# One more expert weight tile held ahead, finer asks for the second couple's tiles, and a gather cut in two

**Profile.** One profiled execution on the slowest core, in us unless ns is written; L12 is line 12 of the kernel. 1 busy time (PEld: TensorE's weight loads), 2 busy tenths in 40 slices (PEclk: granted clock), 3 DMA queues, 4 the chain that ended last, 5 costly groups with the idle time before them and its releaser, 6 DMA issues.

```text
span 1236.4 us, 14479 instructions
## 1 busy us (share of the span) xinstructions
PE 1126.8 (91%) x5725; PEld 590.5 (48%) x5725; DVE 392.5 (32%) x830; ACT 194.2 (16%) x417; POOL 14.8 (1%) x27
## 2 busy tenths in 40 slices
PE   6999999999998998989898989898988989898997
PEld 5878899888333343434243433433343434342432
DVE  6486783534613030303030303122130303030424
ACT  3115423003111010102020201011010101010102
POOL 0110000000000000000000000000000000000000
PEclk8889999999999999999999999999999999999999
DMA  9995653785999999999999999999999999999995
GB/s 360 323 309 203 214 171 102 272 328 217 400 377 430 416 431 432 430 430 431 431 431 431 429 431 431 432 430 430 431 431 432 431 430 430 431 431 430 425 419 234
DMA packets 71066, 467.05 MB, mean 378 GB/s; under 512 B 8532, under 2 KB 33416, under 8 KB 45560
## 3 DMA queue, kind: packets, MB, share of 16 engines
q1 hardware_dynamic: 68384, 460.11, 90.2%
q0 software_dynamic: 1616, 6.23, 1.4%
q10 hardware_dynamic: 1032, 0.23, 0.1%
HBM read 463.93 MB, written 2.62 MB: 377 GB/s over the span
## 4 chain that ended last, share of the span: by engine, by line
PE 72%; DMA 25%; DVE 1%; issue 1%; SPq 1%; ACT 1%; DVEq 0%; ACTq 0%
DMA raw_b<-in_w_mlp_dram 23%; PE ps L1897 21%; PE ps L1919 18%; PE ps L1618 8%; PE ps L1877 5%; PE ps L1870 3%; PE ps L1929 3%; PE ps L1763 2%; PE ps L1629 2%; PE ps L1773 2%; DMA raw_ring<-in_w_ada_dram 2%; PE ps L1716 1%; PE ps L1614 1%; PE ps L1553 1%; SPq L474 1%
## 5 line engine op out<-in xcount | busy, mean ns | idle before, releaser
L1897 PE MATMUL ps<-raw_b,xs 128*64 128x512 f32 x1200 | 334.4, 607 | 32.7 <-DMA raw_b<-in_w_mlp_dram 32.7
L1897 PE MATMUL ps<-raw_ring,xs 128*64 128x512 f32 x816 | 263.3, 632 | 48.5 <-DMA raw_ring<-in_w_mlp_dram 24.8
L1919 PE MATMUL ps<-raw_ring,act 128*64 128x512 f32 x720 | 212.5, 595 | 2.0 <-DVE act L1379 2.0
L1897 PEld LDWEIGHTS ps<-raw_b,xs 128*64 128x64 f32 x1200 | 110.3, 140 | 170.6 <-issue 170.6
L1897 PEld LDWEIGHTS ps<-raw_ring,xs 128*64 128x64 f32 x816 | 86.8, 145 | 201.4 <-issue 201.4
L1395 DVE COPY hs_lin<-ps 128x512 f32<-128x512 f32 x16 | 11.1, 691 | 536.2 <-PE ps L1897 536.2
L1919 PEld LDWEIGHTS ps<-raw_ring,act 128*64 128x64 f32 x720 | 64.8, 137 | 134.9 <-issue 132.2
L1919 PE MATMUL ps<-raw_b,act 128*64 128x512 f32 x304 | 120.4, 595 | 0.0
L1618 PE MATMUL ps<-hT,raw_ring 128*128 128x256 f32 x480 | 105.5, 380 | 0.0
L1618 PEld LDWEIGHTS ps<-hT,raw_ring 128*128 128x128 f32 x480 | 90.6, 190 | 12.8 <-issue 0.9
L836 ACT ACTIVATE h<-ps 128x512 f32<-128x512 f32 x16 | 9.6, 597 | 483.6 <-PE ps L1897 483.6
(11 more groups left out here) (315 smaller groups left out, 871.4 us busy)
## 6 DMA issues: line engine op xcount, KB each, us to landing
raw_b<-in_w_mlp_dram SPq DMA_DIRECT2D x89, 2048.0 KB, 18.0
raw_ring<-in_w_mlp_dram SPq DMA_DIRECT2D x87, 2048.0 KB, 15.6
raw_ring<-in_w_ada_dram SPq DMA_DIRECT2D x24, 1024.0 KB, 9.7
raw_ring<-in_w_in_dram SPq DMA_DIRECT2D x20, 1024.0 KB, 7.1
raw_ring<-in_w_mlp_dram SPq DMA_DIRECT2D x15, 1024.0 KB, 10.5
raw_b<-in_w_mlp_dram SPq DMA_DIRECT2D x5, 1024.0 KB, 11.5
raw_b<-in_w_mlp_dram SPq DMA_DIRECT2D x10, 512.0 KB, 14.8
raw_ring<-in_w_out_dram SPq DMA_DIRECT2D x4, 1024.0 KB, 8.3
```

Source lines behind the costliest of these rows:

```text
L1897: last = mm(ps[64 * ab:64 * ab + 64, nb, :], xs[:, 2 * i + j, SLOTS * ab:SLOTS * ab + SLOTS], expert_slot(slot_of(g, i, ab))[:, 2 * FF * j ...
L1919: last = mm(ps[64 * ab:64 * ab + 64, 4 + nb, :], act[:, 4 * i + j, SLOTS * ab:SLOTS * ab + SLOTS], expert_slot(slot_of(g, W1_TILES + i, ab ...
```

**Old kernel.**

| what | value |
|---|---|
| time, median of 3 runs | 1240.57 us (1238.81 to 1242.39) |
| the profiled execution: its time, its span | 1238.3 us, 1236.4 us |
| PE busy | 1126.8 us (91%) |
| DVE, ACT busy | 392.5 us (32%), 194.2 us (16%) |
| DMA packets | 467.05 MB, mean 378 GB/s over the span |
| granted TensorE clock, mean | 0.969 |

**Computes.**

```python
h = rms_norm(x, norm_mix_w[l]) * (1.0 + scale_m) + shift_m
x = x + gate_m * mixer_block(h, ...)
h = rms_norm(x, norm_ffn_w[l]) * (1.0 + scale_f) + shift_f
logits = h @ w_router + b_router
top_val, top_idx = lax.top_k(logits, 4)
gates = softmax(top_val)
# for each expert e and the tokens xb that chose it:
hm = xb @ w1[e] + b1[e]                      # w1[e]: 1024 x 2048
glu = jnp.minimum(hm[:, :D_FF], 7.0)
lin = jnp.clip(hm[:, D_FF:], -7.0, 7.0)
act = glu * jax.nn.sigmoid(1.702 * glu) * (lin + 1.0)
y = act @ w2[e] + b2[e]                      # w2[e]: 1024 x 1024
x = x + gate_f * sum_over_experts(gates * y)
out = rms_norm(x, final_norm_w)
```

**Patch.**

`act`, `glu`, `lin` and `sig` become four views of one buffer, `hidden_work`, of the size of a tile. Before they are first written, this buffer holds tile 7 (fourth `gate_up` step, second expert), so that eight tiles are held ahead. That tile is asked for whole, once the mixing sub-layer's last residual and the router are done, and no longer in pieces during the first steps. The tiles of couple 0 behind it move on by one slot. Those of couple 1 are asked for in a list of their own, each as its slot comes free; the loop of couples begins at 2. A scratch area of the token parts (`rest`) moves from `z` to `gate_m`. On PE the first couple's `gather(1, 2)` is cut in halves: the first four column blocks now stand behind `hidden`, before the wait for `act`.

```diff
-        act = sb("act", [P, KC, 2 * SLOTS], F32, moe)
-        glu = sb("glu", [P, KC, 2 * SLOTS], F32, moe)
-        lin = sb("lin", [P, KC, 2 * SLOTS], F32, moe)
-        sig = sb("sig", [P, KC, 2 * SLOTS], F32, moe)
+        hidden_work = sb("hidden_work", [P, 4, 2 * SLOTS * KC], F32, moe)
+        act, glu, lin, sig = (hidden_work[:, n, :].rearrange("p (k s) -> p k s", k=KC) for n in range(4))
...
             if s == EXTRA:
                 return extra_tile[:, :]
+            if s == EXTRA + 1:
+                return hidden_work[:, :, :].rearrange("p a n -> p (a n)")
...
-        RING_TILES = EXPERT_RING + 1
-        HELD = 2 * RING_TILES
+        RING_TILES = EXPERT_RING + 2
+        HELD = RING_TILES + EXPERT_RING
...
+            sp.wait_ge(x2_ready, 8)
+            sp.wait_ge(rt_mm, 2)
+            expert_tile(1, 3, 1)
             sp.wait_ge(first_rows, 1)
-            tile_piece(3, 1, slice(0, 1024))
             tile_piece(4, 0, slice(0, 1024))
+            tile_piece(4, 1, slice(0, 1024))
             sp.wait_ge(first_rows, 2)
-            tile_piece(3, 1, slice(1024, 2048))
             tile_piece(4, 0, slice(1024, 2048))
+            tile_piece(4, 1, slice(1024, 2048))
             sp.wait_ge(tile_used, 1)
-            tile_piece(3, 1, slice(2048, 4096))
             tile_piece(4, 0, slice(2048, 4096))
+            tile_piece(4, 1, slice(2048, 4096))
             sp.wait_ge(first_rows, 3)
-            tile_piece(4, 1, slice(0, 2048))
             tile_piece(5, 0, slice(0, 2048))
+            tile_piece(5, 1, slice(0, 2048))
             sp.wait_ge(tile_used, 2)
-            tile_piece(4, 1, slice(2048, 4096))
             tile_piece(5, 0, slice(2048, 4096))
+            tile_piece(5, 1, slice(2048, 4096))
             sp.wait_ge(tile_used, 3)
-            expert_tile(1, 5, 1)
             expert_tile(2, 0, 0, 1)
+            expert_tile(3, 0, 1, 1)
             sp.wait_ge(tile_used, 4)
-            expert_tile(3, 0, 1, 1)
             expert_tile(2, 1, 0, 1)
-            sp.wait_ge(tile_used, 5)
-            expert_tile(3, 1, 1, 1)
-            with sp.Fori(1, PREV) as i:
-                pair_tiles(i, i * 2, i * 2 + 1, 2)
-                pair_tiles(i + 1, i * 2 + 2, i * 2 + 3, 0, 2)
-            for p, (g, q) in enumerate(END[2:], 2):
+            for used in range(5, 8):
+                sp.wait_ge(tile_used, used)
+                expert_tile(3, used - 4, 1, 1)
+                expert_tile(2, used - 3, 0, 1)
+            sp.wait_ge(tile_used, 8)
+            expert_tile(3, 4, 1, 1)
+            sp.wait_ge(tile_used, 9)
+            expert_tile(2, 5, 0, 1)
+            expert_tile(3, 5, 1, 1)
+            with sp.Fori(2, PREV) as i:
+                pair_tiles(i, i * 2, i * 2 + 1)
+            for p, (g, q) in enumerate(END):
...
-            rest = z[:, 6:8, :].rearrange("p a n -> p (a n)")
+            rest = gate_m[:, :]
...
-            def gather(n, bank=4):
+            def gather(n, bank=4, first=0, end=KC):
 
                 pe.wait_ge(pick_ready, n * 4 + 4)
-                for k in range(KC):
+                for k in range(first, end):
...
-                last.then_inc(gather_mm, 1)
+                if end == KC:
+                    last.then_inc(gather_mm, 1)
...
                     hidden(g, False)
+                    gather(1, 2, 0, KC // 2)
                     pe.wait_ge(act_ready, 1)
                     down(g, 0)
-                    gather(1, 2)
+                    gather(1, 2, KC // 2, KC)
```

More of the change, by code:

```diff
@@ L207, in build @@
         raw_full = [sem(f"raw_full{s}") for s in range(RING)]
-        expert_full = [sem(f"expert_full{s}") for s in range(EXPERT_RING + 1)]
+        expert_full = [sem(f"expert_full{s}") for s in range(EXPERT_RING + 2)]
         ada_used = sem("ada_used")
@@ L474, in expert_tile, with pair_tiles @@
                 sp.dma_start(expert_slot(s), src.rearrange("p e n -> p (e n)")).then_inc(expert_full[s], 16)
-            def pair_tiles(g, e_a, e_b, first=0, last=TILES):
-                for q in range(first, last):
+            def pair_tiles(g, e_a, e_b):
+                for q in range(TILES):
                     sp.wait_ge(tile_used, g * TILES + (q + 1 - EXPERT_RING // 2))
```

**Estimate beforehand.** The prediction took weight transfers to bound the kernel from about 311 us on. It summed 4.8 us from the eighth tile, 0.1 us from the asks and nothing from the gather: 1240.6 - 4.9 = 1235.7 us, range 1233.0 to 1239.3 us.

**Effect.** Run time stayed within half a per cent, down by 0.3%.

The changed kernel took 1236.37 us, the median of 7 runs (1233.15 to 1238.02), beside 1238.81 us before (1237.50 to 1242.39, 7 runs): a ratio of 0.997, with a 95% interval of 0.9956 to 0.9985. By the medians and the ratio that is 2.4 to 3.7 us less; the interval, times 1240 us, reaches from 1.9 to 5.5 us. The two profiled executions put it at 5.1 us: their spans are 1236.4 and 1231.3 us. They are one execution of each kernel, and that of the changed one is the fastest of its seven, so the 5.1 us stand at the upper end of what the whole runs allow.

A forecast was written before the change was run, and what follows sets the result against it.

The forecast's parts named there:

- What bounds the kernel: From about 311 us on: weight transfers at 431 GB/s bound it, so the end moves by the DMA idle time removed before.
- the eighth tile fits into the first hole, 4.8 us: At 305 to 310 us: a 2.10 MB tile, asked for about 7 us earlier, fits nearly whole, removing about 4.8 us.
- finer asks, about 0.1 us: At 355 to 360 us: two tiles asked for instead of one, but the backlog ends earlier; gain about 0.1 us.
- the hole at 346 to 350 us is about as large as the one it replaces, 3.6 us: Backlog ends near 346.6 us instead of 356.4, so idle time about equal to that at 355 to 360 us, 3.6 us, appears.
- half the gather frees a slot while the queue is full, nothing reaches the end: Couple 1's gather: 1.4 us of its 2.79 us moves into PE's wait for the activation; no gain at the end.
- The strongest way to the other side: Near 403 us: PE's pause outlasts the fewer queued transfers, giving back up to 4 us; time 1239.8 us, no change.

**Why the prediction was right, and where its steps missed.**

Three terms are used here. Missing transfer is what a stretch moved less than the steady 431 GB/s, told in us of transfer; a hole is a stretch in which it is large. The mark is the start of PE's last `gate_up` step of couple 2, near 440 us, which waits for a transfer. Marks and missing transfer come from one profiled execution of each kernel, ratios from all its runs.

**The outcome.** The forecast was 4.9 us less, out of transfers that start earlier. Measured were a ratio of 0.997 (0.9956 to 0.9985, so 1.9 to 5.5 us less) and, by the traces, 5.1 us less of span. The chance of 0.66 had been given to a gain of over 0.3%; the ratio lies at 0.3%, and its interval on both sides of it. From 440 us on both kernels move 431 GB/s, and 467.05 MB in all, so what counts is how much transfer is missing before that: 11.88 us of it between 300 and 440 us before the change, 6.71 us after.

**The main cause** is that the second couple's tiles are asked for each as its slot comes free, so that every other one is asked for a step earlier: near 347 us two tiles and not one. With those asks alone, seven tiles held and the gather whole, the kernel took 0.9973 of the time before (0.9958 to 0.9989), the hole of 345 to 362 us (3.75 us missing) was closed, and its mark came 3.5 us earlier. With the eighth tile and the cut gather but the asks of before it took 0.9993 (0.9979 to 1.0006), 0.55 us earlier at the mark. One step of that execution took 8.78 us instead of 7.09, at a granted clock of 0.50 in part of it; without this the 0.55 us would be up to 2.2 us, by an estimate, still less than the asks alone gave. The eighth tile and the cut gather add about 0.7 us and 1.0 us to the finer asks in the order in which they were put on, shares that are not well resolved (see what stays open).

**What bounds the kernel** was right: the weight transfers. In couple 2 PE's last `gate_up` step waits for one, and that step started 5.20 us earlier.

**The size was luck in part.** The forecast summed 4.8 us for the first hole and 0.1 us for the second. Measured were 4.3 us for the first (305 to 310 us and around it) and 2.05 us for the second, against 0.6 us newly missing in 315 to 345 us and 0.6 us in 398 to 416 us. The errors nearly cancel, to 5.2 us in all. That the forecast time of 1235.7 us lies so near the 1236.37 us measured is chance too: it was reckoned from 1240.57 us, the median of 3 runs, and 7 runs of the kernel before gave 1238.81 us.

**Step "the eighth tile fits into the first hole, 4.8 us"** was near as a filling and wrong as a gain. In 300 to 315 us the missing transfer went from 6.96 to 2.65 us, 4.3 us filled. But a tile that lands earlier makes the queue end earlier, and the next ask comes only when PE frees a slot. With the tile asked for 7.3 us later and all else as changed, the first hole came back (6.16 us missing), the second one closed (0.00 instead of 1.70 us), the third shrank (0.88 instead of 1.59), and the kernel was only 0.8 us later at the mark. The prediction saw the second hole move, yet booked the tile's gain in full and put the loss on the asks.

**Step "finer asks, about 0.1 us"** was thus mis-assigned; their share, alone, is 3.5 us. As a sum over both parts this does no harm, as a price of each part it misleads: whoever had kept the eighth tile and dropped the finer asks on that advice would have gained 0.55 us in the execution profiled, and up to 2.2 us by the estimate, not 4.8.

**Step "the hole at 346 to 350 us is about as large as the one it replaces, 3.6 us"** was too pessimistic: 345 to 362 us lacks 1.70 us, against 3.75 before. The queue ended about where it had been reckoned: by the rates in steps of 1 us, near 346.5 us (reckoned 346.6), but out of two errors, since before the change it ended near 355.3 us and not at 356.4, and by 345 us the change had moved 3.7 us more of transfer, not 4.9. What the step had wrong is the ask. Before, the queue had been empty for 1.7 us when PE freed a slot and the ask came (356.99 us); now the ask, at 346.69 us, comes as the queue ends, and only the time that a new transfer needs to come up to rate is lost: 254 and 246 GB/s in 346 to 348 and 348 to 350 us.

**Step "half the gather frees a slot while the queue is full, nothing reaches the end"** failed. With the gather whole the slot came 1.1 us later, at 356.46 instead of 355.38 us, and again at 404.18 instead of 403.10 us, and 1.0 us of the 1.4 us reached the mark. The first of these asks met a queue that still had about 2 us to run (the rate fell to 262 GB/s in 358 to 359 us), so a queue that is merely not yet empty is not enough.

**The strongest way to the other side**, a new hole near 403 us, is there: 398 to 416 us lacks 1.59 us instead of 1.00. It gives back 0.6 us, not 4. With the eighth tile and the asks of before it is 2.63 us: there the slot was freed at 407.8 us, nearly as late as before, on a queue that ended near 407 us, and up to 1.7 us of that is the step at the lower clock.

**What stays open** is the eighth tile's own share. Put on top of the finer asks with the gather whole it is 0.7 us, and its early ask alone, with the gather cut, 0.8 us. But the mixing stage ended up to 0.8 us apart in these traces; with that taken off the two are -0.1 and 0.9 us. The medians of whole runs scatter by more than either. The move of the scratch area `rest` was not run by itself.

**What to carry to other kernels.**

Where one resource is full for the whole steady stage, write a ledger of what it misses ahead of that stage, window by window, and predict a change by all the holes at once. Work that is started earlier empties the queue earlier; it is worth its size only if the next slots are also freed and asked for earlier, so look for the next ask behind each hole. An engine with slack still sets when slots come free: while the queue is nearly empty, its microseconds count nearly in full, 1.0 of the gather's 1.4 here. Before one trace is trusted for the worth of a part, look for a step at a lower clock in that stretch.

**What the runs showed of the hardware.**

One core loading tiles of 2 MB kept 431 GB/s over 740 us. That agrees with the Trainium skill, "HBM Reference", section "Specifications (TRN2)", which has about 425 GB/s for a core that streams alone. The Trainium skill, "DMA: Bandwidth & Descriptors", section "Where 436 GB/s comes from", puts the fabric's ceiling at 435 GB/s; the mean of 431 GB/s lies below it (single windows of 10 us read up to 437). It also says that the HBM side, about 358 GB/s, binds for transfers between HBM and SBUF; here, with one core running, it did not, and the measurement decides. The "HBM Reference" of the Trainium skill has about 358 GB/s as the share of each core with both cores of a pair streaming, which no run here shows.

A transfer that is asked for when the queue is empty is not there at once. Before the change the ask came at 356.99 us, and the rate was 16 GB/s in 357 to 358 us, 213 in each of the next two, and 426 in 360 to 361 us.

The granted clock can fall in a stretch that looks the same in two kernels. In couple 2 the last `gate_up` step of 32 matmuls took 7.09 us before and after the change, but 8.60 us with the gather whole; the windows of the latter kernel around it:

```profile
426.00:436.00 10.00, 7.09 (x32) 2.21 (x32) 0.00 (x0) 0.00 (x0) 0.00 (x0) 1.00 1.02 437
436.00:446.00 10.00, 8.52 (x32) 2.85 (x32) 0.69 (x1) 0.60 (x1) 0.00 (x0) 0.83 0.99 424
```

In the changed kernel it fell one step earlier:

```profile
426.00:436.00 10.00, 8.78 (x32) 2.61 (x32) 0.00 (x0) 0.00 (x0) 0.00 (x0) 0.83 1.01 433
```

A mean of 0.83 lies between the two levels of 1.2 and 2.4 GHz: part of the window was granted the lower one. With the gather whole PE had been idle for 2.9 of the 10 us before; but before the change it was idle for 2.8 of the same 10 us, and the clock stayed at 1.00, so what makes it fall is not shown. With the gather whole it cost 1.5 us of that step and nothing of the end, since the next couple's fourth step waits for its transfers anyway: in couple 3 the hidden transposes of this kernel start 0.86 us behind those of the changed one, and at about 1087 us still 0.86 us. Where the queue is about to run dry the same fall has a price: with the eighth tile and the asks of before, a step at the lower clock (8.78 us instead of 7.09) put off the ask that met the end of the queue near 407 us.
